# Turning gathered cache rows: a half-row swap on GpSimd and transposes on TensorE in place of unit-matrix products

## What was changed

On GpSimd, each gathered tile gets three copies of 128 partitions x 128 float32 through a spare tile, each waiting for the one before: the second group of par 0 and the first group of par 1 change places, for kinds 0 and 1. After that the columns of one group lie together as (par, element), 128 wide. A group on TensorE is then four 128x128 transposes, and it waits for the swap of its two tiles. The swap of a round stands on GpSimd behind the issues of that round's gather and window rows.

```diff
@@ -354,6 +354,9 @@
         HEADS_END = max(HEADS_END, at[0])
+        at[0] = HEADS_END
+        swap = take(2, DH)
+        HEADS_END = at[0]
@@ -1546,15 +1549,12 @@
             def turn(r, part):
                 tv = rows_of(r)
                 for m2, kind in turned_groups(r, part):
-                    pe.wait_ge(sem(f"cache_rows_{r % 2}_{m2}"), 32 * (r // 2 + 1))
+                    pe.wait_ge(sem("rows_swapped"), 4 * r + m2 + 1)
                     ring = "vs"[kind]
                     b = fill(pe, ring, ("cT", r, kind, m2))
                     for g in range(2):
                         for q in range(2):
-                            for par in range(2):
-                                c = kind * P + g * DH
-                                last = mm(b[par * DH:(par + 1) * DH, (2 * g + q) * P:(2 * g + q + 1) * P],
-                                          tv[2 * m2 + q][:, par, c:c + DH], ident, True, True)
+                            last = tr(b[:, (2 * g + q) * P:(2 * g + q + 1) * P], tv[2 * m2 + q][:, g, kind * P:(kind + 1) * P])
                     filled(ring, last)
@@ -2458,6 +2458,19 @@
+            swaps = Steps(pool, "swap_step", sem)
+
+            def swap_rows(r):
+                for m2 in range(4):
+                    pool.wait_ge(sem(f"cache_rows_{r % 2}_{m2}"), 32 * (r // 2 + 1))
+                    for m in (2 * m2, 2 * m2 + 1):
+                        v_ = pts[r % 2][:, m, :].rearrange("p (r a g d) -> p r a g d", r=2, a=4, g=2)
+                        first_odd, second_even = v_[:, 0, 0:2, 1, :], v_[:, 1, 0:2, 0, :]
+                        swaps(pool.tensor_copy(swap, first_odd))
+                        swaps(pool.tensor_copy(first_odd, second_even))
+                        swaps(pool.tensor_copy(second_even, swap))
+                    pool.nop().then_inc(sem("rows_swapped"), 1)
@@ -2510,6 +2523,7 @@
             window_rows(0)
+            swap_rows(0)
             joined(pool, "pool")
@@ -2518,6 +2532,7 @@
                 cache_rows(r)
                 window_rows(r)
+                swap_rows(r)
```

## What the kernel has to compute

```python
past = cache_kv[page_table].reshape(B, n_pages * PAGE_SIZE, 4, A_KV, A_DH)   # 4 kinds: k_cmp, v_cmp, k_sel, v_sel
...
kc = _rmsnorm(_compress(rows[:, :, 0], p['cmp_pe_k'], p['cmp_w_k']), p['k_norm_g'][0])
vc = _compress(rows[:, :, 1], p['cmp_pe_v'], p['cmp_w_v'])

def _compress(k_rows, pe, w):
    seg = k_rows.reshape(B, Tk // CMP_STRIDE, CMP_STRIDE, G, Dh)
    blocks = jnp.concatenate([seg[:, :-1], seg[:, 1:]], axis=2)
    return jnp.einsum('bnlgd,lde->bnge', blocks + pe[None, None, :, None, :], w)
```

## Baseline

| | |
|---|---|
| time, median of 3 runs | 1461.81 us (1460.36 to 1463.41) |
| span of the profiled execution, first to last instruction | 1456.9 us |
| PE busy | 1378.5 us, 95% |
| DVE / ACT / POOL busy | 631.9 / 323.6 / 83.6 us |
| stretch 287 to 452 us (the rounds, 165 us): PE busy | 157.7 us |
| stretch 560 to 1457 us: DMA share, rate | 0.99, 420 GB/s |
| granted TensorE clock, mean | 0.992 |

### Its profile

The page is one execution under the profiler, slowest core; times in us unless marked ns, Lnnn a source line. Parts: engine busy times, 40 slices in busy tenths (PEclk is TensorE's granted clock), DMA queues, the critical chain, the costliest instruction groups (busy, mean ns, idle before and its releaser), DMA issues.

```text
span 1456.9 us, 21927 instructions
## 1 busy us (share of the span) xinstructions
PE 1378.5 (95%) x8462; PEld 656.7 (45%) x8462; DVE 631.9 (43%) x1574; ACT 323.6 (22%) x598; POOL 83.6 (6%) x126
## 2 busy tenths in 40 slices
PE   4999999999999999999999999999999999999997
PEld 2457777777776533333333333333333333333332
DVE  1174344478773754444234223422343233323333
ACT  3013222266650241111111111111111111111111
POOL 2201000222202100000000000000000000000000
PEclk9999999999999999999999999999999999999999
DMA  9976843544517869999999999999999999999995
GB/s 335 296 269 237 334 132 96 171 154 146 202 61 243 336 274 427 427 427 427 429 427 428 427 427 428 427 429 427 429 427 427 428 427 429 427 428 428 427 428 232
DMA packets 65571, 502.00 MB, mean 345 GB/s; under 512 B 6464, under 2 KB 12532, under 8 KB 40679
## 3 DMA queue, kind: packets, MB, share of 16 engines
q1 hardware_dynamic: 55056, 463.07, 77.0%
q0 software_dynamic: 10464, 38.23, 7.7%
HBM read 495.71 MB, written 9.15 MB: 347 GB/s over the span
## 4 chain that ended last, share of the span: by engine, by line
PE 46%; DMA 44%; DVE 5%; ACT 3%; issue 2%; POOL 0%; SPq 0%; DVEq 0%; ACTq 0%; POOLq 0%
DMA arena<-in_w_gu 42%; PE bank_v L1233 30%; PE bank_s L1233 14%; PE bank_s L1237 2%; DVE arena L1732 2%; ACT arena L2227 1%; DMA arena<-mod_rows 1%; DVE arena L1744 1%; DMA arena<-in_w_ada 1%; DMA x_rows<-in_x_sample 1%; DVE x_rows L1732 0%; ACT L2227 0%; DVE arena L1729 0%; DVE arena L1736 0%; ACT arena L1130 0%
## 5 line engine op out<-in xcount | busy, mean ns | idle before, releaser
L1233 PE MATMUL bank_v<-arena 128*64 128x512 f32 (+14 forms) x4916 | 814.1, 466 | 43.3 <-DMA arena<-in_w_gu 28.8
L1233 PEld LDWEIGHTS bank_v<-arena 128*64 128x64 f32 (+7 forms) x4916 | 333.6, 136 | 507.4 <-issue 364.3
L1233 PE MATMUL bank_s<-arena 128*64 128x512 f32 (+2 forms) x2004 | 422.5, 503 | 8.1 <-ACT arena L1130 6.6
L1233 PEld LDWEIGHTS bank_s<-arena 128*64 128x64 f32 (+2 forms) x2004 | 180.4, 142 | 196.9 <-issue 141.5
L1008 DVE TENSOR_SCALAR arena<-bank_v 128x512 f32<-128x512 f32 x32 | 22.1, 692 | 413.0 <-PE bank_v L1233 413.0
L1030 DVE TENSOR_TENSOR arena<-bank_v,arena 128x512 f32<-128x512 f32 x128 | 82.5, 686 | 122.7 <-PE bank_v L1233 122.7
L1127 ACT ACTIVATE arena<-arena 128x512 f32<-128x512 f32 x32 | 20.2, 630 | 387.1 <-DVE arena L1008 387.1
L1237 PEld LDWEIGHTS bank_s<-const_tables,arena 128*128 128x128 f32 (+3 forms) x605 | 71.1, 169 | 49.9 <-issue 33.8
L1237 PE MATMUL bank_s<-const_tables,arena 128*128 128x128 f32 (+3 forms) x605 | 92.4, 284 | 1.2 <-DVE arena L1732 0.4
L1035 DVE TENSOR_TENSOR x_rows<-x_rows,arena 128x512 f32<-128x512 f32 x128 | 82.8, 688 | 2.2
L1732 DVE TENSOR_TENSOR arena<-bank_v,arena 32x128 f32<-32x128 f32 (+10 forms) x124 | 46.8, 377 | 68.6 <-PE bank_v L1233 41.1
(11 more groups left out here) (126 smaller groups left out, 652.7 us busy)
## 6 DMA issues: line engine op xcount, KB each, us to landing
arena<-in_w_gu SPq DMA_DIRECT2D x128, 2048.0 KB, 24.1
arena<-in_w_dn SPq DMA_DIRECT2D x64, 2048.0 KB, 21.6
arena<-in_w_ada SPq DMA_DIRECT2D x12, 2048.0 KB, 12.5
arena<-in_w_in SPq DMA_DIRECT2D x10, 2048.0 KB, 11.4
arena<-in_state_win_kv POOLq DMA_DIRECT2D x8, 512.0 KB, 7.1
arena<-in_w_out SPq DMA_DIRECT2D x2, 2048.0 KB, 19.6
out_win_sample<-in_state_win_kv POOLq DMA_DIRECT2D x1, 4064.0 KB, 27.9
x_rows<-in_x_prompt POOLq DMA_DIRECT2D x4, 512.0 KB, 8.5
```

The costliest lines, as they stand in the source:

```text
L1233: return pe.matmul(out, l, r, start=first, stop=last)
```

## Expected

The prediction took TensorE's chain in the rounds as the bound, passing gains and losses about whole to the end. 3.9 us lost in round 0 less 4.3 gained in rounds 1 to 3 is about nothing: 1462.0 us, range 1458 to 1468.

## Timing with the edit

The kernel needs nearly the same time, 0.49% more.

With the change the kernel takes 1468.72 us (median of 7 runs, 1465.17 to 1470.01), against 1460.92 us before (median of 7, 1459.43 to 1463.90). The ratio is 1.0049, with a 95% interval of 1.0037 to 1.0061: slower, by 5 to 9 us. The profiled execution of the change took 1469.94 us; its span is 1468.0 us, the span of before 1456.9.

A forecast was written before the change was run, and what follows sets the result against it.

The forecast's parts named there:

- The estimate of the wait: GpSimd swap in round 0: 24 dependent copies at 0.42 us each, from 288.54 to 298.6 us.
- swapped just in time: Round 1: the third pair of tiles is ready at 19.0 us, wanted at about 19.4 after the gather starts.
- 3.9 us later: Round 0 on TensorE: the last tile is turned at 299.6 us instead of 295.72, a loss of 3.9 us.
- 0.48 us per group in the dense stretch: TensorE: unit products cost about 0.95 us per group, four transposes about 0.47, so each group saves 0.48 us.
- 1.4 us per round, 4.3 in all: Rounds 1 to 3: three groups in the dense stretch ending the round before save 1.4 us per round, 4.3 in all.
- busy 158 of 165 us: TensorE in the rounds: one chain with short hand-overs, so gains or losses there pass to the end about whole.
- I count nothing for them: Rounds 1 to 3: the five earlier groups run beside VectorE's and ScalarE's drains; no gain or loss counted.

The follow-up runs named there:

- early swap: The change with the swap of round 0 issued directly behind the gather's issues, before the window rows; 1461.09 us against 1459.88 before, ratio 1.0013.
- old products in round 0: The change, late swap included, but round 0 turns the swapped rows by the old unit-matrix products; 1468.74 us against 1459.95 before, ratio 1.0055.
- swap alone: The change with its late swap, but all transposes replaced by the old unit-matrix products on the swapped rows; 1466.33 us against 1459.88 before, ratio 1.0040.

## Afterwards

### Why the prediction was wrong

It set 3.9 us lost in round 0 against 4.3 us gained in rounds 1 to 3 and forecast no change at 1462.0 us (1458 to 1468). The kernel takes 1468.7 us, 1.0049 of before.

**The main cause: the swap of round 0 has no lead, and TensorE's clock falls while it waits.** The swap stands behind the issues of the window rows, so it starts just when TensorE wants the rows. TensorE stands idle for 3.74 and 1.56 us, the granted clock falls to 0.50 (1.2 GHz) in the second of these waits and stays there for about 14 us, until 307.3 us, where before it was 1.00 throughout; round 0 takes 24.40 us in place of 17.01. With the same swap issued ahead of the window rows round 0 took 17.15 us and the kernel 1.0013 of before (0.9994 to 1.0033), with all copies and transposes in place. So the place of 24 copies makes 7.25 of the 8.6 us by which the rounds grew. Most of that cost needs none of the change's transposes: with the old products on the swapped rows round 0 took 22.66 us and the kernel 1.0040 of before (1.0025 to 1.0055). With the change as it is, but TensorE kept busy in the same waits by products whose results are overwritten, the clock held and round 0 took 20.52 us: about 3.9 us were the clock, 3.5 the wait. The copies themselves slowed nothing: beside them VectorE and ScalarE took 425 and 384 ns for a copy of 128x256 out of PSUM, against 425 and 383 before. The split of the clock and the wait is read from one profile of each kernel; the launch time with TensorE kept busy, 1.0038 of before, is not clear of the change's 1.0049.

**The estimate of the wait was sound.** The copies were put at 0.42 us each and round 0 at 3.9 us late. They came every 0.37 us, and the wait without the clock cost 3.5 us. That the two agree so well is in part luck: with 0.37 us per copy the prediction's own sum gives 2.7 us, and the 3.5 hold up to half a microsecond of inserted products and a wait of 0.38 us for ScalarE. That the later rounds would be swapped just in time was right: there TensorE never waits for the swap.

**The step that failed first: "3.9 us later" was the whole price of the wait.** Round 0 lost 7.39 us. The sum had no term for the clock, although TensorE had to stand idle until the first tiles were swapped. The low clock outlasted the wait: the swap was done at 298.8 us, and the compression that started at 303.56 still took 8.92 us in place of 7.1.

**The step that failed second: 0.48 us per group in the dense stretch, "1.4 us per round, 4.3 in all".** The transposes are as much shorter as said, but in these stretches another chain ends nearly at the same time: the prompt's attention units, whose scores go through VectorE and ScalarE before TensorE can turn the probabilities. After the change TensorE waits up to 1.2 us per round for them, 3.1 us in all, and without the copies on GpSimd just as long. With the early swap, transposes only in the dense stretch of rounds 1 to 3 and the clock held, these waits were again 3.1 us, and the three rounds gained 0.7 us together. That TensorE was busy 158 of 165 us did not mean that it alone set the pace.

**"I count nothing for them" was too kind to the five groups turned a round ahead.** TensorE waits there for VectorE's and ScalarE's drains (the emptying of PSUM banks): 0.3 us per round before, 2.0 us after the change. Shorter work there became idleness, and around it the clock fell: in the change's profile in rounds 2 and 3 (36.39 and 35.40 us, against 36.13 and 34.44 before). With the old products put back in these groups alone, and the early swap, the clock stayed at 1.00 from 316 to 422 us, rounds 1 to 3 were 1.9 us shorter than with the early swap alone, and the kernel took 0.9997 of before (0.9985 to 1.0008). The launch times of these two overlap, so the 1.9 us rest on one profile each. The old products both fill the time and replace the transposes; no run here shows which of the two holds the clock.

**What stays open.** In all five profiles in which the five groups were transposed, rounds 2 and 3 lost the clock; in the three in which they were products, none of rounds 1 to 3 did. But round 1 lost it in only three of the five, not in the change's own, so single microseconds of one profile are not to be read as the change's. With the old products in round 0 alone the low clock there lasted about 7 us in place of 14 and round 0 was 1.7 us shorter, but the time did not fall; in that profile round 1 lost its clock and 1.7 us. No run separates in what share of executions that happens.

### What to carry to other kernels

Before giving a dependent step to an idle engine, look where its input is ready and where its output is wanted: here the same copies cost 7 us of round 0 behind the window rows' issues and almost nothing in front of them (round 0 took 17.15 us against 17.01 before), where their input had been waiting. Price an idle time of several microseconds on TensorE with the slower work that follows it, read from the granted clock, and don't expect a gain from shorter work on TensorE in places where it waits for drains anyway. And when a dense stretch of TensorE gets shorter, ask which other engine's chain ends next: here one ended within a microsecond.

### What the runs showed of the hardware

- After a fall of the clock, what TensorE did mattered. In round 0 of the change, doing nearly only transposes, it stayed at 0.50 from 293.6 to 303.5 us, and rose at about 307.3 us, 3.7 us into the products of the compression. Where the same groups were products, it fell at 294.8 and 291.5 us and was back at about 298.2 us (swap alone) and 298.4 us (old products in round 0).
- Much shorter idleness than 3.7 us went with a fall, where transposes stood around it: 1.89 us behind 4.4 us of transposes and a few small products with the early swap, 0.92 and 1.21 us in round 2 of the change.
- A copy of 128x128 float32 on GpSimd took 0.29 us, and a chain of dependent ones came at 0.355 us from start to start within a pair of tiles. The Trainium skill, Perfetto Trace Analysis, in the section GPSIMD Engine Instruction, advises to time GpSimd instructions "by the start-to-start spacing of consecutive instructions"; the two numbers of this trace differ by 0.06 us per copy, and the spacing is what TensorE waited for.
- Copies on GpSimd did not slow VectorE or ScalarE beside them: in round 0 VectorE's copies of 128x256 float32 out of PSUM took 425 ns with and without them, ScalarE's 384 and 383 ns.
